# Decays, grams and block inverses of the gated DeltaNet by head pairs beside the key and value blocks, with the masks on the decays made by DVE

## The chip, the cores and the metric

One Trainium2 chip, all 8 cores, one launch. The sequence of 16 meta tokens and 1024 tokens is causal, so each core computes keys and values for everything up to its own 128 tokens (left-padded to the same 1040 rows on every core) and the output of its own 128 tokens only. No core talks to another. The time is that of the slowest core in microseconds. An engine works through its own queue in order: TensorE (PE) multiplies matrices into PSUM, DVE (VectorE), ACT (ScalarE) and POOL (GpSimd) work elementwise, SP issues DMAs. They wait for each other by semaphores.

## The reference

A decoder block: layer norm; a mixer of a causal pooling branch and a chunked gated DeltaNet; a residual and layer norm; a product-key expert layer; layer norm. The part that matters here, per head and per chunk of 64 tokens (17 chunks, 8 heads; q, k and v come from a projection, a causal convolution of 4 taps and silu):

```python
gcum = jnp.cumsum(gch, axis=-1)
diff = gcum[..., :, None] - gcum[..., None, :]
decay = jnp.where(causal, jnp.exp(jnp.where(causal, diff, 0.0)), 0.0)
kb = kc * bc[..., None]
a_mat = jnp.where(strict, jnp.einsum('nbhid,nbhjd->nbhij', kb, kc) * decay, 0.0)
rhs = jnp.concatenate([vc * bc[..., None], kb * jnp.exp(gcum)[..., None]], axis=-1)
sol = lax.linalg.triangular_solve(eye + a_mat, rhs, left_side=True, lower=True, unit_diagonal=True)
```

The kernel calls `k k^T` of a head and chunk its gram, `exp(diff)` its decay, their masked product times -beta/|k|^2 the matrix A, and inverts `I + A` by blocks: 16x16 blocks first (15 rounds, row by row, for all blocks of all chunks and heads at once), then 32 and 64.

## The kernel before

Phases follow each other with a barrier of all engines between them.

`embed_norm_phase` (ln0) makes the normalised, transposed input in two fp32r parts, `hT_hi` and `hT_lo`, and the logits of beta and g, in pieces of 260 columns (`PIECE`).

`keys_values_phase` (kv) makes 16 blocks of 128 columns, 8 heads of keys, then 8 of values. SP loads a block's weights (512 KB, two buffers), ACT rounds them (`hi_part`), DVE takes the rest (`lo_part`), TensorE multiplies 8 steps of 12 matmuls (3 products of the parts, 4 pieces of 260 columns, 4 banks of PSUM, two sets), ACT copies the sums out (`take`), DVE convolves (`convolve`, 4 instructions of 1040 columns), ACT applies silu into `KT` or `VT`. Y and C have two buffers each. The first block also makes `beta` and `g` for all chunks (`logit_rows`, and a chain of small ACT and DVE instructions). The last block goes piece by piece.

`own_phase` multiplies 20 blocks of weights (`OWN_KINDS`: pool, q, z) with the core's own 144 columns, then 8 blocks of gates. Beside them run, by groups of two chunks and 8 heads: `decays` (POOL product `gd`, TensorE L741 with `upper`, ACT exp L791), `gram` (TensorE L752), the weights of A (DVE L910 to L917), the product of decay and mask on POOL (L698), A on DVE (L903), its store to DRAM (`store_a`, L649, layout `whole`: two halves of 64 rows of 256 values), the gather of its 16x16 blocks from there (`gather`, L657, rows of 16 values), and after the last block the 15 rounds on DVE (L924, L925). At the start the DRAM image of Z is filled with zeros (L675); at the end the inverted blocks are scattered into it (L693). SP issues all of these DMAs and all loads of weights, in one order: from the block with index 9 on, a load, a store, sometimes a gather. Each weight load waits until TensorE has used the buffer (4 buffers), each store waits for its A.

`delta_phase` loads A and Z chunk by chunk in a ring of four (L1022, L1023), joins the inverse and runs the recurrence over 17 chunks. The phases behind it (mix, experts) have no part in the change; the experts' gathers of table rows fill the last third of the span.

## Time and profile before

| | us |
|---|---|
| median of 3 runs (1044.69 to 1049.51) | 1046.24 |
| profiled execution, whole | 1049.25 |
| its span, slowest core | 1047.6 |
| ln0 | 0 to 61.4 |
| kv | 61.4 to 254.85 |
| own: blocks | 255.6 to 375.0 |
| own: gates, Z stores | 375.0 to 406.8 |
| delta | 406.8 to 562 |
| mix, experts | 563 to 1047.6 |

Over the span PE is busy for 822.1 us (78%), DVE 556.8 (53%), POOL 314.8 (30%), ACT 237.4 (23%). The span is from the first to the last instruction of a core; the whole execution is 1.65 us longer. The table's borders are read from the timeline: the last instruction of a phase and the first of the next. A busy share says how long an engine worked, not what it waited for; the bracket at the end of a timeline row says that: idle us ahead of it, and who ended the idling.

### The profile page before, as it was taken

The numbers are of one execution on the slowest core, as the hardware profiler recorded it, in microseconds if no ns is written. First come the engines' busy times: TensorE is split into PE (matmuls) and PEld (weight loads), VectorE is DVE, ScalarE is ACT, GpSimd is POOL, SyncE is SP. The second block draws the span as 40 slices with busy tenths as digits, with TensorE's granted clock in tenths as the row PEclk, the third lists the DMA queues.
The fourth block names the chain that finished last, engine by engine and source line by source line (L and its number), as shares of the span: only waits on it lengthen the run. The fifth ranks groups of instructions, "written<-read, shape, count | busy, mean of one in ns | idle before, by whom it ended". The sixth has DMA issues, their size and how long they took to land. (4 is left out here: it accounts for less than half of the span.)

```text
span 1047.6 us, 14249 instructions; the slowest of 8 cores (1035.9 to 1047.6 us)
## 1 busy us (share of the span) xinstructions
PE 822.1 (78%) x5588; PEld 600.6 (57%) x5588; DVE 556.8 (53%) x1167; ACT 237.4 (23%) x508; POOL 314.8 (30%) x292
## 2 busy tenths in 40 slices
PE   1599999997785595899988979887767667676676
PEld 0489999997575484788885459432323223232232
DVE  5835544545475171476664137647373747464444
ACT  2533222232211022223322012412121212111111
POOL 4700000002221002688981004343434333233320
PEclk9999999999988597799998878877888888998889
DMA  5111111111943544111146936999999999999995
GB/s 185 60 44 41 41 41 61 41 62 53 191 161 103 170 159 92 43 33 41 35 160 236 323 137 221 341 332 343 336 342 342 335 345 333 336 345 334 339 338 190
DMA packets 58056, 200.68 MB, mean 192 GB/s; under 512 B 22390, under 2 KB 31222, under 8 KB 40070
## 3 DMA queue, kind: packets, MB, share of 16 engines
q0 software_dynamic: 18432, 134.23, 37.5%
q1 hardware_dynamic: 39558, 65.55, 20.8%
q8 instruction: 45, 0.74, 0.3%
q14 instruction: 21, 0.17, 0.1%
HBM read 194.21 MB, written 5.55 MB: 191 GB/s over the span
## 5 line engine op out<-in xcount | busy, mean ns | idle before, releaser
L1510 PE MATMUL peer_acc<-peer_rows,peer_diag 128*128 128x512 f32 x176 | 94.4, 697 | 37.2 <-ACT peer_diag L1550 37.0
L1510 PE MATMUL peer_acc<-kT,peer_diag 128*128 128x512 f32 x168 | 92.0, 697 | 34.8 <-ACT peer_diag L1550 34.8
L1510 PE MATMUL peer_acc<-vT,peer_diag 128*128 128x512 f32 x168 | 91.8, 696 | 32.0 <-ACT peer_diag L1550 32.0
L1510 PEld LDWEIGHTS peer_acc<-peer_rows,peer_diag 128*128 128x128 f32 x176 | 38.6, 225 | 92.9 <-issue 47.1
L1510 PEld LDWEIGHTS peer_acc<-kT,peer_diag 128*128 128x128 f32 x168 | 36.7, 226 | 88.8 <-ACT peer_diag L1550 45.0
L1510 PEld LDWEIGHTS peer_acc<-vT,peer_diag 128*128 128x128 f32 x168 | 36.7, 224 | 84.7 <-issue 44.0
L1602 DVE SCALAR_TENSOR_TENSOR peer_rows<-peer_rows,h_own 128x1024 f32<-128x1024 f32 x44 | 53.3, 1224 | 54.4 <-DMA peer_rows<-in_peer_uv,peer_idx 54.3
L1472 POOL DMA_INDIRECT peer_rows<-in_peer_uv,peer_idx x44 | 49.3, 1120 | 101.1 <-PE peer_acc L1510 82.6
L1602 DVE SCALAR_TENSOR_TENSOR vT<-vT,h_own 128x1024 f32<-128x1024 f32 x42 | 51.2, 1227 | 50.2 <-DMA vT<-in_peer_uv,peer_idx 50.0
L1602 DVE SCALAR_TENSOR_TENSOR kT<-kT,h_own 128x1024 f32<-128x1024 f32 x42 | 51.1, 1225 | 49.7 <-DMA kT<-in_peer_uv,peer_idx 49.6
L437 PE MATMUL kv_m<-hT_hi,kv_wl 128*128 128x260 f32 x480 | 77.4, 283 | 0.0
L437 PE MATMUL kv_m<-hT_hi,kv_wh 128*128 128x260 f32 x480 | 77.0, 282 | 0.0
L437 PE MATMUL kv_m<-hT_lo,kv_wh 128*128 128x260 f32 x480 | 77.0, 282 | 0.0
L1545 ACT ACTIVATE peer_gelu<-peer_hid 128x4 f32<-128x4 f32 (+2 forms) x36 | 7.4, 205 | 278.0 <-DVE vT L1602 97.2
L1472 POOL DMA_INDIRECT kT<-in_peer_uv,peer_idx x42 | 46.7, 1112 | 72.8 <-PE peer_acc L1510 68.0
L1472 POOL DMA_INDIRECT vT<-in_peer_uv,peer_idx x42 | 44.2, 1051 | 80.2 <-PE peer_acc L1510 71.6
L437 PEld LDWEIGHTS kv_m<-hT_hi,kv_wl 128*128 128x128 f32 x480 | 66.0, 188 | 0.0
L437 PEld LDWEIGHTS kv_m<-hT_hi,kv_wh 128*128 128x128 f32 x480 | 65.9, 189 | 0.0
L512 DVE SCALAR_TENSOR_TENSOR kv_c<-kv_y,kv_taps,kv_c 128x1040 f32<-128x1040 f32 (+1 forms) x57 | 64.5, 1131 | 2.0
L437 PEld LDWEIGHTS kv_m<-hT_lo,kv_wh 128*128 128x128 f32 x480 | 65.4, 188 | 0.0
L699 POOL MEMSET own_eps<- 128x1 f32 x1 | 0.1, 101 | 193.3 <-POOLq L97 193.3
L760 PE MATMUL own_m<-hT_win,w_own 128*128 128x144 f32 x160 | 31.0, 365 | 24.3 <-DMA w_own<-in_w_own 19.5
(327 smaller groups left out, 1512.2 us busy)
## 6 DMA issues: line engine op xcount, KB each, us to landing
w_kv<-in_w_kv SPq DMA_DIRECT2D x16, 512.0 KB, 3.6
own_wg<-in_w_gates SPq DMA_DIRECT2D x8, 1024.0 KB, 6.5
w_own<-in_w_own SPq DMA_DIRECT2D x10, 512.0 KB, 7.4
...
```

Source lines behind the costliest of these rows:

```text
L437: last = nc.tensor.matmul(M[u][:, c, 0:PIECE], w[:, b, :], k[h][:, b, c * PIECE:(c + 1) * PIECE], start=b == 0 and w is WH[u] and h == "hT ...
L512: ins = nc.vector.scalar_tensor_tensor(out=c, in0=y[:, j:j + size], scalar=taps[:, n, j:j + 1], in1=c, op0=ALU.mult, op1=ALU.add)
L699: pool.memset(eps[:], L2_EPS).then_inc(sig["setup"], 1)
L760: last = nc.tensor.matmul(M[n % 2][:, 0:WIN], W[n % BUFS][:, b, :], k["hT_win"][:, b, :], start=b == 0, stop=b == DB - 1)
L1472: nc.gpsimd.indirect_dma_start(ROWS[s % RING], None, io["peer_uv"], bass.IndirectOffsetOnAxis(ap=IDX[:, s:s + 1], axis=0)).then_inc(rows_i ...
L1510: last = nc.tensor.matmul(ACC[:, c, :], DIAG[s % DIAGS][:], ROWS[s % RING][:, D + c * 512:D + (c + 1) * 512], start=False, stop=s == SLOTS ...
L1545: nc.scalar.activation(GEL[:, mine.start:mine.stop], HID[:, mine.start:mine.stop], ACT.Gelu).then_inc(sig["gelu"], 1)
L1602: stt(out=u, in0=u, scalar=1.0, in1=k["h1"][:], op0=ALU.mult, op1=ALU.mult, accum_out=HID[:, s:s + 1]).then_inc(sig["dot"], 1)
```

## The change

- ln0 and kv: three pieces of 348, 348 and 344 columns instead of four of 260 (72 matmuls a block instead of 96), which leaves two banks of PSUM free (`X`). One weight buffer (`KV_BUFS`), one Y, one C; DVE's order in an iteration is `lo_part` of block n+2, then `convolve(n)`.
- Decays, grams and A move from own to kv, by pairs of heads m = 0 to 3 and, in each pair, three parts of 6, 6 and 5 chunks. The decays of pair m stand in block 2m+2 ahead of its steps 5, 6, 7, its grams in block 2m+3 ahead of steps 2, 4, 6. One buffer A serves product, exp, mask and A in place; POOL makes the next pair's product when the store has landed. DVE applies the mask (`em`), POOL the last factor.
- The zero fill stands on SP's queue ahead of the second weight load; `store_a` and `gather` go by pairs; the rounds run on DVE in iterations 11 to 14.
- own: 6 weight buffers, 4 gate buffers, all gate loads behind the block loads; the Z blocks are stored from ACT's queue, four DMAs ahead of each of the first five takes; ln and exps for be and ub come first. SP loads A and Z of the first four chunks of delta at the end of own instead of at the start of delta.

```diff
+DELTA_RING = 4
 QUERY_TILES = 2
 ALPHA = 2.0 ** 0.25
 LN_EPS, RMS_EPS, L2_EPS = 1e-5, 1e-6, 1e-6
 LOWEST = -3.0e38
-PIECES = 4
-PIECE = T // PIECES
+BOUNDS = (0, 348, 696, T)
+PIECES = len(BOUNDS) - 1
+PARTS_16 = (range(0, 6), range(6, 12), range(12, N_CHUNKS))
+KV_BUFS = 1
...
+    decay_block = {2 * m + 2: m for m in range(PAIRS)}
+    gram_block = {2 * m + 3: m for m in range(PAIRS)}
+    DECAY_AT, GRAM_AT = (5, 6, 7), (2, 4, 6)
+    rounds_at = {11: range(1, 8), 12: range(8, 11), 13: range(11, 14), 14: range(14, BLK)}
...
+        Y, C = ph.sb("y", [P, TAPS - 1 + T]), ph.sb("c", [P, T])
...
+        decay_bank = lambda m, i: X[(6 * m + i) % 2]
+        gram_bank = lambda m, i: X[(6 * m + SUBS + i) % 2]
...
+            def store_a(m):
+                sp.wait_ge(sig["a"], SUBS * (m + 1))
+                for e in range(2):
+                    sp.dma_start(pair_half(io["a_skewed"], m, e), A[rows(e)]).then_inc(a_stored, 16)
+
+            def gather(m):
+                sp.wait_ge(a_stored, 32 * (m + 1))
+                for s in range(SLOTS_16):
+                    sp.dma_start(lanes(AB, s, m), blocks_of(io["a_skewed"], s, m)).then_inc(gathered, 16)
+
             sp.dma_start(taps[:], io["kv_taps"].rearrange("p (n j) -> p n j", j=TAPS)).then_inc(consts_in, 16)
             for e in range(2):
-                rows = slice(e * CHUNK, (e + 1) * CHUNK)
-                sp.dma_start(rate[rows, :], row_bcast(io["a_log"][e], CHUNK)).then_inc(consts_in, 16)
-                sp.dma_start(dtb[rows, :], row_bcast(io["dt_bias"][e], CHUNK)).then_inc(consts_in, 16)
-            for n in range(2, N):
-                sp.wait_ge(sig["wl"], n - 1)
+                sp.dma_start(rate[rows(e), :], row_bcast(io["a_log"][e], CHUNK)).then_inc(consts_in, 16)
+                sp.dma_start(dtb[rows(e), :], row_bcast(io["dt_bias"][e], CHUNK)).then_inc(consts_in, 16)
+            sp.wait_ge(sig["consts"], 4)
+            sp.dma_start(io["z_skewed"].rearrange("(c p w) -> p c w", p=P, w=SKEWED // P),
+                         ZERO.unsqueeze(1).to_broadcast([P, N_CHUNKS, SKEWED // P])).then_inc(zeroed, 16)
+            for n in range(KV_BUFS, N):
+                sp.wait_ge(sig["wl"], n)
                 load_block(sp, k, io, "w_kv", n)
-                if n == N - 1:
-                    for i in range(len(k["w_own"])):
-                        load_block(sp, k, io, "w_own", i)
+                if n - 6 in (0, 2, 4, 6):
+                    store_a((n - 6) // 2)
+                if n - 7 in (0, 2, 4, 6):
+                    gather((n - 7) // 2)
+            for i in range(len(k["w_own"])):
+                load_block(sp, k, io, "w_own", i)
+            sp.wait_ge(zeroed, 16)
...
+            pool.wait_ge(sig["g"], 1)
+            for e in range(2):
+                nc.gpsimd.tensor_copy(GH[rows(e), :, :, e], k["g"][rows(e)]).then_inc(sig["g_half"], 1)
+                pool.wait_ge(sig["g_half"], 1 + e)
+            pool.wait_ge(sig["ba_t"], 1)
+            for m in range(PAIRS):
+                if m:
+                    pool.wait_ge(a_stored, 32 * m)
+                for i in range(SUBS):
+                    mul(part(i), masked(k["c_lower"], i), factor(k["g"], m, i)).then_inc(sig["gd"], 1)
+                for i in range(SUBS):
+                    pool.wait_ge(sig["a1"], SUBS * m + i + 1)
+                    mul(part(i), part(i), factor(bk, m, i)).then_inc(sig["a"], 1)
...
+            def decays(m, i):
+                pe.wait_ge(sig["gd"], SUBS * m + i + 1)
+                if i == 2:
+                    pe.wait_ge(sig["e"], SUBS * m + 1)
+                elif m:
+                    pe.wait_ge(sig["a1"], SUBS * m - 1 + i)
+                elif i == 0:
+                    pe.wait_ge(sig["exp"], 2)
+                    pe.wait_ge(sig["ends"], 3)
+                nc.tensor.matmul(bank(decay_bank(m, i), i), k["upper"][:], part(i), start=True, stop=True).then_inc(sig["d_raw"], 1)
+
+            def gram(m, i):
+                if i == 0:
+                    pe.wait_ge(sig["silu"], 2 * (2 * m + 2))
+                if i < 2:
+                    pe.wait_ge(sig["e"], SUBS * m + 2 + i)
+                else:
+                    pe.wait_ge(sig["a1"], SUBS * m + 1)
+                for j, c in enumerate(PARTS_16[i]):
+                    for e in range(2):
+                        kt = k["KT"][:, c, 2 * m + e, :]
+                        last = nc.tensor.matmul(gram_bank(m, i)[rows(e), j * CHUNK:(j + 1) * CHUNK], kt, kt, start=True, stop=True)
+                last.then_inc(sig["gram_raw"], 1)
...
+                    if n == 1 and b == 3:
+                        sums()
+                    if n in decay_block and b in DECAY_AT:
+                        decays(decay_block[n], DECAY_AT.index(b))
+                    if n in gram_block and b in GRAM_AT:
+                        gram(gram_block[n], GRAM_AT.index(b))
...
             def take(n):
                 act.wait_ge(sig["mm"], n + 1)
-                if n >= 2:
-                    act.wait_ge(sig["c"], n - 1)
-                nc.scalar.copy(pieces(Y[n % 2][:, TAPS - 1:]), banks(n % 2)).then_inc(sig["y"], 1)
+                if n:
+                    act.wait_ge(sig["c"], n)
+                nc.scalar.copy(Y[:, TAPS - 1:TAPS - 1 + BOUNDS[2]].rearrange("p (a b) -> p a b", a=2), M[n % 2][:, 0:2, 0:size_of(0)]).then_inc(sig["y"], 1)
+                nc.scalar.copy(Y[:, TAPS - 1 + BOUNDS[2]:], M[n % 2][:, 2, 0:size_of(2)]).then_inc(sig["y"], 1)
...
+                if n + 1 in decay_block:
+                    m = decay_block[n + 1]
+                    for i in range(SUBS):
+                        act.wait_ge(sig["d_raw"], SUBS * m + i + 1)
+                        exp(part(i), bank(decay_bank(m, i), i)).then_inc(sig["e"], 1)
...
+            def weigh(m, i):
+                dve.wait_ge(sig["gram_raw"], SUBS * m + i + 1)
+                g, dg = bank(gram_bank(m, i), i), DG[:, 0:len(PARTS_16[i])]
+                ch.step(stt(out=dg, in0=g, scalar=L2_EPS, in1=masked(diagonal, i), op0=ALU.add, op1=ALU.mult))
+                ch.step(nc.vector.tensor_reduce(norm_sq[:, span(i), m], dg, AX.X, ALU.add))
+                ch.step(nc.vector.reciprocal(bk[:, span(i), m], norm_sq[:, span(i), m]))
+                stt(out=bk[:, span(i), m], in0=bk[:, span(i), m], scalar=-1.0, in1=k["beta"][:, span(i), m], op0=ALU.mult, op1=ALU.mult).then_inc(sig["bk"], 1)
+                dve.wait_ge(sig["bk"], SUBS * m + i + 1)
+                dve.wait_ge(sig["em"], SUBS * m + i + 1)
+                tt(part(i), g, part(i), ALU.mult).then_inc(sig["a1"], 1)
+
+            def rounds(which):
+                for r in which:
+                    ch.step(tt(TMP[:, :, 0:r, 0:r], BZ[:, :, 0:r, 0:r], AB[:, :, r, 0:r].unsqueeze(2).to_broadcast([P, SLOTS_16, r, r]), ALU.mult))
+                    nc.vector.tensor_reduce(BZ[:, :, 0:r, r], TMP[:, :, 0:r, 0:r], AX.X, ALU.add).then_inc(sig["rows"], 1)
+                    dve.wait_ge(sig["rows"], r)
...
             for n in range(N - 1):
-                convolve(n)
                 if n + 2 < N:
                     lo_part(n + 2)
+                convolve(n, 0, T, 2 * (n + 1))
+                if n + 1 in gram_block:
+                    for i in range(SUBS):
+                        weigh(gram_block[n + 1], i)
+                if n == 0:
+                    dve.wait_ge(sig["sums"], 1)
+                    sums = lambda j: X[0][:, j * NC:(j + 1) * NC].rearrange("p (c m) -> p c m", m=PAIRS)
+                    nc.vector.tensor_copy(cum[:], sums(0)).then_inc(sig["ends"], 1)
+                    nc.vector.tensor_copy(ks[:], sums(1)).then_inc(sig["ends"], 1)
+                    dve.wait_ge(sig["ends"], 2)
+                    tt(ks[:], ks[:], cum[:], ALU.subtract).then_inc(sig["ends"], 1)
+                if n + 1 in decay_block:
+                    m = decay_block[n + 1]
+                    for i in range(SUBS):
+                        dve.wait_ge(sig["e"], SUBS * m + i + 1)
+                        tt(part(i), part(i), masked(k["c_lower"], i), ALU.mult).then_inc(sig["em"], 1)
+                if n == 1:
+                    dve.wait_ge(sig["consts"], 5)
+                    ch.step(nc.vector.tensor_copy(BZ[:], ID16.unsqueeze(1).to_broadcast([P, SLOTS_16, BLK, BLK])))
+                if n in rounds_at:
+                    if rounds_at[n][0] == 1:
+                        dve.wait_ge(gathered, 16 * SLOTS_16 * PAIRS)
+                        dve.wait_ge(a_stored, 32 * PAIRS)
+                    rounds(rounds_at[n])
...
+def pair_half(t, m, e):
+
+    return bass.AP(tensor=t.tensor, offset=e * (SKEWED // 2) + m * CHUNK, ap=[[PAIRS * CHUNK, CHUNK], [SKEWED, N_CHUNKS], [1, CHUNK]])
...
-    AHEAD, BUFS = len(k["w_own"]), 4
-    GATE, GBUFS = 256, 3
+    AHEAD, BUFS = len(k["w_own"]), 6
+    GATE, GBUFS = 256, 4
...
             for n in range(BUFS, N):
                 sp.wait_ge(sig["mm"], n - BUFS + 1)
                 load_block(sp, k, io, "w_own", n)
-                if 0 <= n - STORE_LAG < len(groups):
-                    store_a(n - STORE_LAG)
-                if n in gathers_at:
-                    gather(gathers_at[n])
-                if n % 4 == 3 and n // 4 <= GBUFS:
-                    load_gates(n // 4 - 1)
-            gather(SLOTS_16 - 1)
-            for g in range(GBUFS, GATES):
+            for g in range(GATES):
                 load_gates(g)
-            sp.wait_ge(zeroed, 16)
-            sp.wait_ge(sig["rows"], BLK - 1)
-            for s in range(SLOTS_16):
-                for m in range(PAIRS):
-                    sp.dma_start(blocks_of(io["z_skewed"], s, m), lanes(BZ, s, m)).then_inc(z_stored, 16)
             sp.wait_ge(z_stored, 16 * SLOTS_16 * PAIRS)
+            for c in range(DELTA_RING):
+                load_inverse(sp, k, io, c)
...
-            act.wait_ge(sig["ends"], 1)
-            exp(ks[:], ks[:]).then_inc(sig["exp"], 1)
-            exp(CD[:].rearrange("p c h -> p (c h)"), GR[0][:, 2 * NC:4 * NC]).then_inc(sig["exp"], 1)
+            nc.scalar.activation(lnr[:], lnr[:], ACT.Ln).then_inc(sig["ln"], 1)
+            act.wait_ge(sig["ln_half"], 2)
+            exp(be[:], be[:]).then_inc(sig["ln"], 1)
+            exp(ub[:], lnr[:]).then_inc(sig["ln"], 1)
             for n, kind in enumerate(OWN_KINDS):
+                if n < SLOTS_16:
+                    for m in range(PAIRS):
+                        act.dma_start(blocks_of(io["z_skewed"], n, m), lanes(BZ, n, m)).then_inc(z_stored, 16)
...
+def load_inverse(sp, k, io, c):
+
+    q = c % DELTA_RING
+    sp.dma_start(k["AN"][q][:], whole(io["a_skewed"], c)).then_inc(k["a_in"][q], 16)
+    sp.dma_start(k["ZT"][q][:], whole(io["z_skewed"], c)).then_inc(k["z_in"][q], 16)
```

## Rows read from the trace of the kernel before

**Rows 1.** Stretches: start:end, length, busy us (records) by engine, clock, DMA share, GB/s.
```profile
101.00:182.00 81.00, 81.00 (x677) 81.00 (x676) 41.25 (x35) 21.97 (x29) 0.00 (x0) 1.00 0.15 47
...
322.00:375.00 53.00, 27.98 (x132) 26.38 (x133) 14.50 (x39) 4.31 (x17) 2.53 (x2) 0.65 0.43 125
375.00:403.00 28.00, 27.75 (x130) 24.06 (x128) 18.36 (x33) 9.15 (x18) 0.00 (x0) 1.00 0.69 203
...
416.00:427.00 11.00, 8.29 (x80) 7.55 (x78) 2.61 (x6) 1.22 (x3) 5.00 (x5) 0.51 0.14 49
...
575.00:593.00 18.00, 17.32 (x37) 7.50 (x36) 3.11 (x5) 0.59 (x1) 0.00 (x0) 0.81 0.99 321
```

**Rows 2.** Timeline (start us, us, engine, line, what), kv stage, ACT and TensorE.
```profile
89.80 1.03 ACT L453 COPY kv_y<-kv_m 128x1040 f32<-128x1040 f32 x1 [3.47 <-PE kv_m L437]
...
150.07 0.64 PE L437 MATMUL kv_m<-hT_hi,kv_wh 128*128 128x260 f32 x4
...
250.70 0.28 PE L337 MATMUL kv_m<-hT_hi,kv_wl 128*128 128x260 f32 x1
```

**Rows 3.** Timeline, own stage's last block, gates, inversion.
```profile
372.95 2.23 PE L760 MATMUL own_m<-hT_win,own_w 128*128 128x144 f32 x16
375.01 17.43 PE L786 MATMUL own_mg<-own_wg,hT_win 128*128 128x256 f32 x80
...
390.44 1.33 DVE L925 TENSOR_REDUCE own_z_blocks<-own_row_products 128x75 f32<-128x1125 f32 x1
```

**Rows 4.** Timeline, start of delta.
```profile
415.50 2.71 SPq L1023 DMA_DIRECT2D delta_zt<-z_skewed  x1
415.51 1.12 PE L1082 MATMUL delta_bt<-delta_zt,delta_m 128*64 128x64 f32 x16 [6.74 <-DMA delta_zt<-z_skewed]
```

**Rows 5.** Timeline, the zero fill and the block behind it.
```profile
260.10 0.39 SPq L675 DMA_DIRECT2D z_skewed<-own_zero  x1
...
284.12 4.21 PE L760 MATMUL own_m<-hT_win,w_own 128*128 128x144 f32 x16 [4.24 <-DMA w_own<-in_w_own]
```

**Rows 6.** Timeline, kv stage, DVE, and its tail.
```profile
76.06 0.23 DVE L537 TENSOR_TENSOR g<-g,kv_rate 128x68 f32<-128x68 f32 x1
79.42 0.76 DVE L510 TENSOR_SCALAR kv_c<-kv_y,kv_taps 128x1040 f32<-128x1040 f32 x1 [3.13 <-ACT kv_y L453]
80.22 3.98 DVE L512 SCALAR_TENSOR_TENSOR kv_c<-kv_y,kv_taps,kv_c 128x1040 f32<-128x1040 f32 x3
86.37 1.23 DVE L503 TENSOR_TENSOR kv_wl<-w_kv,kv_wh 128x1024 fp32r<-128x1024 f32 x1 [2.17 <-ACT kv_wh L447]
...
252.81 1.54 DVE L512 SCALAR_TENSOR_TENSOR kv_c<-kv_y,kv_taps,kv_c 128x260 f32<-128x260 f32 x3
...
254.38 0.47 ACT L494 ACTIVATE vT<-kv_c 128x320 f32<-128x320 f32 x1 [0.95 <-DVE kv_c L512]
```

**Rows 7.** DMA issues on SP (ns min/median/max), and packets from 400 to 406 us.
```profile
L693 SPq DMA_DIRECT2D z_skewed<-own_z_blocks x20: 297/492/1744, 392.9 to 403.8; - x20
...
L657 SPq DMA_DIRECT2D own_a_blocks<-a_skewed x20: 325/1276/4251, 301.2 to 369.0; - x20
...
DMA packets 5280, 0.33 MB, mean 55 GB/s; under 512 B 5280, under 2 KB 5280, under 8 KB 5280
```

**Rows 8.** Timeline, own stage, pieces that move: TensorE, DVE, POOL.
```profile
265.26 1.02 PE L741 MATMUL own_decay<-own_gd,const_upper 128*128 128x512 f32 x2
...
278.73 1.15 PE L752 MATMUL own_mg<-kT 128*64 128x64 f32 x32
...
279.24 0.42 DVE L910 SCALAR_TENSOR_TENSOR own_norms<-own_gram,own_diagonals 128x256 f32<-128x256 f32 x1
...
290.38 0.68 DVE L910 SCALAR_TENSOR_TENSOR own_norms<-own_mg,own_diagonals 128x512 f32<-128x512 f32 x1
...
272.94 1.04 POOL L698 TENSOR_TENSOR own_gd<-const_c_lower,g 128x512 f32<-128x512 f32 x1 [0.83 <-PE own_decay L741]
```

**Rows 9.** Page, part 2: GB/s in 40 slices of the span.
```profile
GB/s 185 60 44 41 41 41 61 41 62 53 191 161 103 170 159 92 43 33 41 35 160 236 323 137 221 341 332 343 336 342 342 335 345 333 336 345 334 339 338 190
```

More of the change, by code:

```diff
@@ L407, in logit_rows @@
                 pe.wait_ge(sig["ba_rows"], 1)
-                for i, chunks in enumerate(parts):
-                    for j, c in enumerate(chunks):
-                        for e in range(2):
-                            last = nc.tensor.matmul(M[1][e * CHUNK:(e + 1) * CHUNK, i, ROWS_AT + j * 16:ROWS_AT + (j + 1) * 16], ba[:, c * CHUNK:(c + 1) * CHUNK],
-                                                    k["ident"][0:16, 0:16], start=True, stop=True)
-                last.then_inc(sig["ba_t"], 1)
@@ L536, in _ @@
             ch.step(nc.vector.tensor_scalar(rate[:], rate[:], -1.0, None, ALU.mult))
-            ch.step(tt(k["g"][:], k["g"][:], per_chunk(rate), ALU.mult))
+            tt(k["g"][:], k["g"][:], per_chunk(rate), ALU.mult).then_inc(sig["g"], 1)
+            dve.wait_ge(sig["g"], 1)
+            for e in range(2):
+                ch.mark(nc.vector.tensor_copy(diagonal[rows(e)], k["ident"][rows(e), rows(e)]))
+            dve.wait_ge(sig["setup"], 4)
             for n in range(N - 1):
-                convolve(n)
```

359 lines of the change are left out of this document (131 added, 228 removed).

## The prediction

> **What bounds the kernel now.** I read the slices of the page, then the stretches, then the timeline engine by engine. Three stages matter. The key and value stage ends at 254.85 us [rows 6]; TensorE is busy in every microsecond of it at 2.4 GHz, while DVE works half the time, POOL never, and the DMA engines 15% [rows 1]. A block of 96 matmuls takes 96x0.120 = 11.52 us [rows 1, 2]. The own stage (255.6 to 406.8) is the other way round: from 322 to 375 TensorE is busy half the time at a mean clock of 0.65 [rows 1], since its weights stand on SP's queue behind the stores and gathers of the decay work. Then come the gates, 28.3 us without a gap, beside which DVE inverts the 16x16 blocks (30 instructions, the last one at 390.44 [rows 3]), then the scattered stores of Z until about 406, then delta, whose first product waits 6.74 us for Z [rows 4]. So what bounds the own stage is queues, and the change moves work from there under a stage that has no free TensorE time. From 407 on nothing but the first loads changes.
>
> **Working, by stages.** All in the time of the profiled execution (1049.25 us, 3.0 above the median of the runs). T(n) is the end of kv block n on TensorE; before, T(0)=78.3, T(1)=89.8 (ACT's take [rows 2]), T(9)=182, T(15)=251.
>
> *Length of a block.* The matmuls of 260 columns follow each other every 0.120 us (four take 0.64, one 0.28 [rows 2]): 260/2.4 = 0.108 and 11 ns more. 72 of 348 or 344 columns cost, if the 11 ns are per instruction, 48x0.156+24x0.154 = 11.2 us; if they grow with the columns, 11.5 (no gain); if they vanish as for the gates, 10.6: there a record of 256 columns takes 17.4/80 = 0.217 us [rows 3], and 2x256/2.4 is 0.213 (an f32 product shows as two records, each as long as two passes). I take 11.15 (1.39 for each of 8 steps), the nearest shape.
>
> *Start.* The zero fill of Z now stands on SP's queue ahead of the weights of block 1. Before, it was issued at 260.10, and the weight load right behind it let TensorE go on at 284.12, 23.6 us after its issue [rows 5]. Now the fill goes out at about 64.6 (after POOL's memsets: 3 us from 61.4), so block 1's weights land near 88; before they were there at 64. ACT splits them (1.0), DVE too (1.23 [rows 6]): TensorE starts block 1 at 90.4 instead of 78.3. The chain for g, which ended at 76.3 [rows 6], 5.2 us after the logits were read, sits behind the same split: g at 96.3, its halves by POOL at 97.1, the sums in block 1 at 97.6. TensorE has meanwhile done 3 steps, at half clock: after the 4.24 us wait at 284 a block took 4.21 instead of 2.23 us [rows 5, 3]. One us for the sums, five steps of 1.39: T(1)=105.5, **+15.7**. Bounds: +3 (the load passes the fill) and +19.
>
> *Decay blocks 2, 4, 6, 8.* Three matmuls of 384, 384 and 320 columns; 512 took 1.02 with its drain [rows 8], 0.85 at the gates' pace, so 0.64+0.64+0.55. The third waits for the first exp, which is behind take (1.1), split (1.0), DVE's split (1.23), convolution (4.75 from 79.42 on [rows 6]), silu (1.3) and a table load (1.28). For m=0 that is T(1)+12.0, so block 2 takes 14.1. For m=1..3 there is a round trip: POOL makes the next product for the decays only when A of the pair before is stored. DVE ends that pair's weighing about 0.5 us into the decay block (below), POOL multiplies (0.8; 512 took 1.04 [rows 8]), SP comes to the stores after the next weight load, 4.0 us into the block. Two stores of 1088 runs of 256 B, issued in 1.2 each (512 runs took 0.49 [rows 7]) and moved at the rate of the Z stores, also many short runs (5280 packets in 6 us at half load [rows 7]), land at about 9. POOL 0.8: TensorE has its operand at 9.9 and wants it after five steps, at 7.0. **Stall 2.9**, block 15.9. Bounds: at the 2.7 us per 128 KB of the loads of A and Z [rows 4], 557 KB need 11.6 us and the stall is 7 longer; landed by 6, it is nothing.
>
> *Gram blocks 3, 5, 7, 9.* 16 products took 1.08 us (1.15 with the drain [rows 8]), so the parts of 12, 12 and 10 take 0.81, 0.81, 0.68. Per part DVE makes product with the diagonal, sum, reciprocal, factor, product. 256 elements cost 0.42, 512 cost 0.68 [rows 8], 384 then 0.55: 3x0.55+0.2+0.17 = 2.1 us with gaps. It starts after the convolution, at 8.3; the third gram wants its bank after six steps, at 10.0, and has it at 10.5. Block 14.0; DVE ends at 14.4.
>
> Blocks 2 to 9: 14.1+3x15.9+4x14.0 = 117.8 against 8x11.52 = 92.2: **+25.6**, of which the moved matmuls are some 16.
>
> *Blocks 10 to 15.* 6x11.15 against 69: **-2.1**. The masks by DVE (0.55 each, three a pair) end before the next block wants DVE: nothing on the path; without that cover 12x0.55 = 6.6.
>
> *Tail.* The rounds of the inversion go to DVE in blocks 11 to 14 (4.1, 3.6, 5.6, 5.1 us; 30 instructions, the last of 1.33 [rows 3]). Iteration 13 has 1.2+4.75+5.6 = 11.6, begun at 2.3: it ends 2.8 us late, then 4.75+5.2, and only 12.8 us into the last block can DVE convolve that block's three pieces, 2.25 each (260 columns: 0.35 and 1.54 for three [rows 6]). With a silu that ends at T(15)+8.9; before at T(15)+3.9 [rows 2, 6]. **+5.0**. The own stage begins at 255.6+44.2 = 299.8.
>
> *Own stage, blocks.* No decays, grams, stores of A or gathers. TensorE: 2.06 us a block and 0.3 for mix or sums; six weight buffers, 0.524 MB in 2.4 us is 218 GB/s, where the last third of the span shows some 340 [rows 9]. ACT now does ln and two exps with two table loads first (4 us), then issues 4 scattered stores ahead of each of its first five takes, 0.49 us each [rows 7]: take of block 4 at 18. TensorE can't start block 6 before it. 14x2.45 = 34.3, 1.5 for the slow start: 54 us against 119.4 (255.6 to 375.0). **-65.4**. Bounds: 48 (ACT holds nothing) and 70 (each store takes ACT as long as a gather took SP, 1.28 [rows 7]: 20x0.8 = 16 more).
>
> *Gates.* 28.3 as before; all loads come late, but four buffers begin 14 us ahead. *End of stage.* The Z stores are long done, but SP must issue eight loads of A and Z behind the last gate load, which it issues 13.8 us into the gates. They move one per 2.7 us; the last is issued some 19 us later, after the last gate. **+2.1** (3.5 us after the last gate before, 5.6 now; 0 to +6 more).
>
> *Delta start.* Z is there; the first product comes 4.2 us into the stage (POOL's memsets 2.9, mask 1.25) instead of 8.7. **-4.5**.
>
> Sum: 15.7+25.6-2.1+5.0-65.4+2.1-4.5 = -23.6: 1025.7 for the profiled run, **1023** as a median.
>
> **A rule beside the rows.** The loads of A and Z run at 49 GB/s on 0.14 of the DMA engines' time [rows 1]. The Trainium skill ("DMA: Bandwidth & Descriptors", Why a DMA increments its semaphore by 16 and not by 1) says that a copy uses the largest number of engines up to 16 that divides the slowest dimension of both sides. By that rule `whole`, whose slowest dimension is 2, has two engines, which the share bears out, and `pair_half`, with 64, would have sixteen: the short stall, and not the 7 us more; no row shows a transfer of that form.
>
> **Rivals.** (a) *The store round trip decides* (ends on the slower side). If `pair_half` moves at the rate of `whole`, each of three decay blocks waits 7 us more, and after 10 us of waiting TensorE restarts at half clock for some 6 us (3.1 lost, as at 284): 3x10 = 30, so 1053. It turns the sign from 8 us a pair. For it: it is the rate of every store and load of A in the trace. Against: the Z stores went over all engines [rows 7]. Chance 0.09. (b) *ACT is held by its stores*: the queues are full of weights just then, as when a gather took 1.28: +16, 1039. Against: the Z stores beside the last gate loads took 0.49. Chance 0.18. (c) *The fill does not hold the weights*, -12: 1011. Against: the row at 284. Chance 0.11. (d) *The stores land in time and a block shrinks to 10.6*: -9 and -8, 1006 to 1014. Chance 0.12. (e) *The own stage's clock falls*: after 575 TensorE's f32 work ran at a mean clock of 0.81, while the gates had 1.00 [rows 1]; on 65 us of matmuls +15, 1038. Chance 0.08. (f) The move does nothing, the kv stage lengthening by as much as the own stage shrinks: it needs +68 where I have +44, 1047, and no row gives it but (a) with a longer wait. 0.02.
>
> **Numbers.** Forecast 0.40, for 1015 to 1032. The range, 1008 to 1041, takes in (b), (c) and (e) and part of (d); outside stand (a), (f) and the rest. Within 0.5% of before (what a measurement can hardly tell from nothing) is 1041.0 to 1051.5. Faster: forecast, (c), (d) and most of (b) and (e), 0.82; same 0.08; slower 0.10.
>
> **What would show it.** Right: DVE and POOL busy in the kv stage; TensorE idle some 12 us ahead of block 1, with the weights' DMA behind it; about 3 us ahead of the first decay product of pairs 1 to 3, released by POOL; the last silu 9 us after the last kv matmul; own blocks every 2.4 us from the seventh on without a wait for weights; delta near 388. Wrong: no wait ahead of block 1; waits of 10 us at the decays; own blocks of 3 us and more released by ACT or DMA; a kv stage longer by less than 30 or more than 55 us.

## The result, and the profile after

The changed kernel takes 1042.09 us (median of 20 runs) where the kernel before, run beside it, takes 1049.57. Some runs of either kernel fall in a state that is some per cent slower, 6 of these 20, so the ratio, 0.9906 with a 95% interval of 0.9877 to 0.9936, is taken from the other runs, whose median is 1038.8 for the changed kernel. It is faster by some 10 us, in the direction forecast and less than half the size (23.6). 1042.09 stands 1.1 us outside the forecast range; 0.9906 of 1046.24, the median from which the forecast started, is 1036.4 and stands inside. The profiled execution took 1034.57 us and its cores span 1023.4 to 1032.7 (before: 1035.9 to 1047.6).

First the page of the changed kernel: span, engines, slices.

```profile
span 1032.7 us, 13461 instructions; the slowest of 8 cores (1023.4 to 1032.7 us)
...
PE 795.9 (77%) x5186; PEld 580.3 (56%) x5186; DVE 550.7 (53%) x1169; ACT 251.0 (24%) x534; POOL 319.0 (31%) x297
...
DMA  5263122213208771011156939999999999999995
GB/s 168 61 69 83 41 46 66 60 35 75 75 3 224 237 266 38 24 35 39 36 175 234 325 130 314 333 344 330 343 339 340 336 338 341 335 329 343 336 330 195
```

PE's busy time fell by 26 us (822.1 before), DVE's by 6, and the span by 15: nothing that the shares tell says where. The slices say a little: the last third is as before [rows 9], and one slice of 3 GB/s (the last key and value block and its tail) and one of 38 GB/s stand on either side of the own stage. The second is the end of the gates, and it comes back below.

The stages need the timeline. I took one instruction of each border on all eight cores; the table has their median for T(1), in us from the span's start, and below it the differences of the medians. The right column is the forecast's term.

| | before | after | change | forecast |
|---|---|---|---|---|
| T(1), take of kv block 1 | 89.2 | 102.2 | +13.0 | +15.7 |
| T(1) to T(9) | 92.2 | 126.5 | +34.3 | +25.6 |
| T(9) to last silu | 72.9 | 76.0 | +3.1 | +2.9 |
| last silu to own take 19 | 119.5 | 59.3 | -60.2 | -65.4 |
| to last gate | 27.8 | 27.6 | -0.2 | 0 |
| to first instruction of delta | 4.2 | 7.7 | +3.5 | +2.1 |
| to first product of delta | 8.6 | 4.2 | -4.4 | -4.5 |
| from there to the mix stage | 147.2 | 147.9 | +0.7 | 0 |
| sum, at the mix stage | 561.6 | 551.4 | -10.2 | -23.6 |

The sum is what the timed ratio says, 1% of 1046. Of the 13.4 us between it and the forecast, 8.7 lie in blocks 2 to 9 and 5.2 in the own blocks; the other rows together lie 0.5 on the good side.

The start, core 3, timeline (start, us, engine, line; in brackets the idle time and who ended it; SPq, ACTq: a DMA issue by that engine):

```profile
62.85 0.57 SPq L427 DMA_DIRECT2D z_skewed<-qT  x1
63.47 23.56 SPq L359 DMA_DIRECT2D w_kv<-in_w_kv  x2
...
84.37 1.04 ACT L547 CAST kv_wh<-w_kv 128x1024 fp32r<-128x1024 f32 x1 [20.00 <-DMA w_kv<-in_w_kv]
...
86.73 1.23 PE L535 MATMUL kv_m<-hT_hi,kv_wh 128*128 128x348 f32 x3 [9.23 <-DVE kv_wl L612]
```

The fill goes out at 62.85 and the weights of block 1 behind it at 63.47. ScalarE can split them only at 84.37, TensorE starts block 1 at 86.73, and while both transfers run the DMA engines move 2.18 and 0.52 MB in some 21 us, 130 GB/s on the mean. That is rows 5 over again in another place.

A decay block with its round trip (pair 1, block 4), the same core:

```profile
130.78 0.73 POOL L442 TENSOR_TENSOR room<-room,qT 128x320 f32<-128x320 f32 x1 [1.04 <-DVE room L635]
...
133.09 1.22 DVE L612 TENSOR_TENSOR kv_wl<-w_kv,kv_wh 128x1024 fp32r<-128x1024 f32 x1 [2.38 <-ACT kv_wh L547]
...
134.71 1.37 SPq L415 DMA_DIRECT2D a_skewed<-room  x2
...
137.45 0.63 PE L535 MATMUL kv_m<-hT_hi,kv_wl 128*128 128x348 f32 x3
...
140.69 2.32 POOL L442 TENSOR_TENSOR room<-const_c_lower,g 128x384 f32<-128x384 f32 x3 [9.18 <-DMA a_skewed<-room]
...
141.59 0.91 PE L493 MATMUL kv_x<-room,const_upper 128*128 128x384 f32 x2 [3.50 <-POOL room L442]
...
143.64 1.07 PE L535 MATMUL kv_m<-hT_hi,kv_wl 128*128 128x348 f32 x3
144.51 1.48 PE L493 MATMUL kv_x<-room,const_upper 128*128 128x384 f32 x2
...
146.96 0.64 PE L535 MATMUL kv_m<-hT_hi,kv_wl 128*128 128x348 f32 x3
```

A is whole at 131.51 (130.78 and 0.73). The store leaves at 134.71: SP first waits for DVE's low part (ends 134.31) and issues the weight load that this frees. The store lands at 140.6, and TensorE's 3.50 us of waiting are there, with POOL as releaser. Then come rows that no term of the forecast has: three matmuls take 1.03 to 1.07 us where they took 0.63, until 146.5. The stretches of core 3 (start:end, length, busy us and records by PE, PEld, DVE, ACT, POOL, granted clock, DMA share, GB/s) show the clock:

```profile
116.00:131.00 15.00, 15.00 (x146) 14.14 (x145) 12.99 (x22) 4.48 (x6) 1.90 (x3) 1.00 0.12 37
131.00:150.00 19.00, 15.50 (x82) 14.19 (x82) 7.41 (x8) 6.31 (x10) 2.84 (x4) 0.91 0.25 57
150.00:164.00 14.00, 14.00 (x140) 13.15 (x139) 11.43 (x20) 4.09 (x7) 2.00 (x3) 1.00 0.25 49
164.00:184.00 20.00, 15.32 (x78) 13.84 (x77) 7.41 (x8) 5.89 (x9) 2.74 (x4) 0.83 0.24 55
```

In the gram blocks the clock is whole, in the decay blocks of pairs 1 and 2 its mean is 0.91 and 0.83: after the wait TensorE ran at 1.2 GHz for some 3.4 us of the 19 and 6.8 of the 20 (the missing 0.09 and 0.17 of the stretches, doubled).

The clock did not fall after every such wait. Block 8 on core 0 and on core 1, the first decay product and the stretch of the block:

```profile
208.45 0.91 PE L493 MATMUL kv_x<-room,const_upper 128*128 128x384 f32 x2 [3.28 <-POOL room L442]
198.00:215.00 17.00, 13.72 (x81) 12.74 (x80) 7.41 (x8) 6.01 (x10) 2.86 (x4) 1.00 0.28 65
```
```profile
204.72 1.65 PE L493 MATMUL kv_x<-room,const_upper 128*128 128x384 f32 x2 [3.27 <-POOL room L442]
194.00:214.00 20.00, 16.73 (x84) 15.08 (x83) 7.42 (x9) 6.17 (x10) 3.05 (x4) 0.83 0.22 55
```

The waits are equal, the blocks take 16.8 and 19.3 us. Blocks 4, 6 and 8 of eight cores are 24 cases, with waits of 3.1 to 4.7 us (mean 3.6). In five the clock stayed at 1.00, after waits of 3.12 to 3.49, and the block without its wait took 13.5 us in each. In the other 19 it fell, after waits from 3.06 on, and the block without its wait took 15.0 to 16.4. So the wait and the clock can be priced apart: the clock cost 1.5 to 2.9 us where it fell, 1.6 on the mean of all 24. What decides between the two cases no run here shows.

Over eight cores block 2, without a round trip, takes 13.4 us, blocks 4, 6 and 8 take 18.0, 19.9 and 17.8, the gram blocks 14.3 to 14.4.

The own stage's first blocks:

```profile
307.25 2.84 SPq L359 DMA_DIRECT2D own_w<-in_w_own  x4
...
311.80 0.68 SPq L783 DMA_DIRECT2D own_pool_scale<-in_pool_scale  x1
...
318.95 4.21 PE L820 MATMUL own_m<-hT_win,w_own 128*128 128x144 f32 x16 [8.29 <-DMA own_pool_scale<-in_pool_scale]
...
325.73 3.67 ACTq L856 DMA_DIRECT2D z_skewed<-z_blocks  x4
...
329.50 0.28 ACT L869 COPY own_xp<-own_m 128x144 f32<-128x144 f32 x1 [3.41 <-issue]
...
330.48 3.56 ACTq L856 DMA_DIRECT2D z_skewed<-z_blocks  x3
...
334.09 0.28 ACT L863 COPY own_yq<-own_m 128x144 f32<-128x144 f32 x1 [4.04 <-issue]
```

These are rows of core 3. Two holds follow each other. TensorE waits after block 0 (8.29 us here, 6.2 to 8.3 on the eight cores), and ScalarE behind it, for four small loads (taps, norm gain, pool weights, scale), which stand on SP's queue behind four block loads; then the takes of blocks 3 and 4 are late behind ScalarE's own issues, which name themselves as the wait. From block 6 on a block takes 2.2 us and no weights are waited for.

The end of the stage:

```profile
394.97 2.85 SPq L974 DMA_DIRECT2D an<-a_skewed  x1
397.86 2.85 SPq L975 DMA_DIRECT2D zt<-z_skewed  x1
...
401.97 1.09 PE L1089 MATMUL delta_bx<-const_ident,kT 128*128 128x128 f32 x4 [7.50 <-PEq L100]
```

The last gate is over at 394.5; SP issues until 400.7, and the phase ends only then.

### The profile page after: what moved, and what is told of

It reads as the page before. It is cut to its first block and busy times, and to the rows that moved or that the text cites. A ratio compares the mean times of both kernels' runs of the same rounds, so it can differ in the third digit from the quotient of the medians.

```text
span 1032.7 us, 13461 instructions; the slowest of 8 cores (1023.4 to 1032.7 us)
## 1 busy us (share of the span) xinstructions
PE 795.9 (77%) x5186; PEld 580.3 (56%) x5186; DVE 550.7 (53%) x1169; ACT 251.0 (24%) x534; POOL 319.0 (31%) x297
## 5 line engine op out<-in xcount | busy, mean ns | idle before, releaser
L1512 PE MATMUL peer_acc<-vT,peer_diag 128*128 128x512 f32 x168 | 90.3, 686 | 34.0 <-ACT peer_diag L1552 34.0
L535 PE MATMUL kv_m<-hT_hi,kv_wh 128*128 128x348 f32 x360 | 83.4, 340 | 9.2 <-DVE kv_wl L612 9.2
L1604 DVE SCALAR_TENSOR_TENSOR peer_rows<-peer_rows,h_own 128x1024 f32<-128x1024 f32 x44 | 53.5, 1225 | 57.2 <-DMA peer_rows<-in_peer_uv,peer_idx 57.1
L535 PE MATMUL kv_m<-hT_lo,kv_wh 128*128 128x348 f32 x360 | 77.9, 325 | 0.0
L535 PE MATMUL kv_m<-hT_hi,kv_wl 128*128 128x348 f32 x360 | 77.8, 325 | 0.0
L1474 POOL DMA_INDIRECT vT<-in_peer_uv,peer_idx x42 | 47.3, 1126 | 79.6 <-PE peer_acc L1512 73.7
L535 PEld LDWEIGHTS kv_m<-hT_hi,kv_wh 128*128 128x128 f32 x360 | 61.6, 192 | 14.0 <-DVE kv_wl L612 9.5
L621 DVE SCALAR_TENSOR_TENSOR kv_c<-kv_y,kv_taps,kv_c 128x1040 f32<-128x1040 f32 (+2 forms) x54 | 64.6, 1197 | 1.9
L535 PEld LDWEIGHTS kv_m<-hT_hi,kv_wl 128*128 128x128 f32 x360 | 61.9, 192 | 0.0
L535 PEld LDWEIGHTS kv_m<-hT_lo,kv_wh 128*128 128x128 f32 x360 | 61.9, 192 | 0.0
L612 DVE TENSOR_TENSOR kv_wl<-w_kv,kv_wh 128x1024 fp32r<-128x1024 f32 x16 | 19.6, 1225 | 63.7 <-ACT kv_wh L547 63.6
L1219 DVE COPY delta_v_rows<-delta_bt 128x512 f32<-128x512 f32 x17 | 11.7, 691 | 62.0 <-POOL delta_x L1040 34.0
## 6 DMA issues: line engine op xcount, KB each, us to landing
vT<-in_w_branches SPq DMA_DIRECT2D x1, 4096.0 KB, 21.1
mix_w_out<-in_w_out SPq DMA_DIRECT2D x1, 4096.0 KB, 17.8
```

The costliest lines, as they stand in the source:

```text
L535: last = nc.tensor.matmul(M[u][:, c, 0:size_of(c)], w[:, b, :], k[h][:, b, BOUNDS[c]:BOUNDS[c + 1]], start=b == 0 and w is not wl and h == ...
L612: tt(WL[n % 2][:], W[n % KV_BUFS][:], WH[n % 2][:].bitcast(F32), ALU.subtract).then_inc(sig["wl"], 1)
L621: ins = stt(out=c, in0=y[:, j:j + size], scalar=taps[:, n, j:j + 1], in1=c, op0=ALU.mult, op1=ALU.add)
L1219: nc.vector.tensor_copy(VR[u][:], bt[:]).then_inc(sig["vr"], 1)
L1474: nc.gpsimd.indirect_dma_start(ROWS[s % RING], None, io["peer_uv"], bass.IndirectOffsetOnAxis(ap=IDX[:, s:s + 1], axis=0)).then_inc(rows_i ...
L1512: last = nc.tensor.matmul(ACC[:, c, :], DIAG[s % DIAGS][:], ROWS[s % RING][:, D + c * 512:D + (c + 1) * 512], start=False, stop=s == SLOTS ...
```

## The experiments

Each edit is made in the changed kernel. Ratios are to the kernel before, run beside them; the changed kernel's is 0.9906. The other columns are differences of medians over the cores, as above. For the difference between two ratios the intervals allow some 0.0035, or 4 us, so below that I go by the stages.

| | ratio, 95% | T(1) | T(1) to T(9) | own blocks |
|---|---|---|---|---|
| changed kernel | 0.9906 (0.9877 to 0.9936) | 102.2 | 126.5 | 59.3 |
| e3_store_first | 0.9763 (0.9742 to 0.9784) | 101.3 | 112.3 | 60.5 |
| e2_fill_pieces | 0.9795 (0.9769 to 0.9821) | 89.3 | 129.6 | 58.0 |
| e1_consts_first | 0.9905 (0.9885 to 0.9925) | 101.5 | 126.3 | 58.3 |
| e4_z_stores_pool | 0.9867 (0.9846 to 0.9888) | 101.7 | 128.2 | 57.1 |
| e8_consts_and_pool | 0.9803 (0.9784 to 0.9822) | 100.1 | 127.3 | 49.7 |
| e6_four_buffers | 0.9868 (0.9849 to 0.9887) | 101.5 | 126.8 | 57.9 |
| e5_masks_pool | 0.9906 (0.9887 to 0.9924) | 103.3 | 127.1 | 59.5 |
| e7_inverse_halves | 0.9855 (0.9835 to 0.9876) | 101.5 | 128.6 | 58.9 |
| c1_three | 0.9635 (0.9613 to 0.9657) | 90.3 | 112.3 | 57.3 |
| c2_five | 0.9502 (0.9483 to 0.9520) | 89.9 | 114.2 | 49.0 |

**Stores of A ahead of the weight load.**

```diff
             for n in range(KV_BUFS, N):
+                if n - 6 in (0, 2, 4, 6):
+                    store_a((n - 6) // 2)
                 sp.wait_ge(sig["wl"], n)
                 load_block(sp, k, io, "w_kv", n)
-                if n - 6 in (0, 2, 4, 6):
-                    store_a((n - 6) // 2)
```

> Changed kernel with each store of A issued ahead of the weight load of the same step on SyncE's queue: in the changed kernel A is whole at 131.5 us, and the store leaves only at 134.7 us, behind the wait for the previous weights' low part (DVE ends it at 134.3) and the load's own issue. Theory A (the decay blocks of pairs 1 to 3 are long by the wait of POOL for the store, and by TensorE's half clock after the stall that it makes): the store leaves 3 us earlier and lands 3 to 4.5 us earlier, TensorE's stall at the first decay product goes from 3.5 us to 0 to 0.5, the clock is not lowered, and blocks 4, 6 and 8 take 13.5 to 14.5 us instead of 19.9, 17.8 and 18; takes 1 to 9 take 23 to 27 us over the kernel before instead of 34; program 8 to 13 us shorter than the changed kernel (ratio 0.978 to 0.983). Theory B (the length is that of the decay work itself on ScalarE, DVE and POOL): blocks 4, 6 and 8 stay above 17 us although the store lands earlier. Theory C (the late store only moves the weight load's landing): the blocks gain the stall and lose 1 to 2 us each in ScalarE waits for w_kv.

Measured 0.9763, 15 us under the changed kernel, and more than A's upper end. From T(1) to T(9) it takes 20 us more than the kernel before, where A had 23 to 27. Blocks 4, 6 and 8 take 13.8 us on every core. Block 4 of this kernel, core 4, by the timeline, and its stretch in the columns used above:

```profile
131.82 1.39 SPq L415 DMA_DIRECT2D a_skewed<-room  x2
...
137.09 4.03 POOL L442 TENSOR_TENSOR room<-const_c_lower,g 128x384 f32<-128x384 f32 x3 [5.29 <-DMA a_skewed<-room]
...
138.68 0.91 PE L493 MATMUL kv_x<-room,const_upper 128*128 128x384 f32 x2 [0.33 <-POOL room L442]
```
```profile
131.00:150.00 19.00, 18.67 (x130) 17.38 (x129) 10.57 (x11) 9.11 (x13) 4.76 (x4) 1.00 0.33 61
```

The store lands 5.3 us after its issue (6.0 in the changed kernel), at 137.1. TensorE waits 0.33 us, and its clock stays at 2.4 GHz. 13.8 less that wait is 13.5, the length that the five blocks with a whole clock had without theirs. So waits of 3.1 to 4.7 us, with the clock that fell behind most of them, cost 4 to 6 us a block by the medians (2.8 to 6.5 in single blocks); B and C are out.

**Zero fill in four pieces.**

```diff
+    ZEROS_AT = {2: (0, 4), 3: (4, 8), 4: (8, 12), 5: (12, N_CHUNKS)}
...
-            sp.dma_start(io["z_skewed"].rearrange("(c p w) -> p c w", p=P, w=SKEWED // P),
-                         ZERO.unsqueeze(1).to_broadcast([P, N_CHUNKS, SKEWED // P])).then_inc(zeroed, 16)
+            zeros = lambda c0, c1: sp.dma_start(io["z_skewed"].rearrange("(c p w) -> p c w", p=P, w=SKEWED // P)[:, c0:c1],
+                                                ZERO.unsqueeze(1).to_broadcast([P, c1 - c0, SKEWED // P])).then_inc(zeroed, 16)
...
                 load_block(sp, k, io, "w_kv", n)
+                if n in ZEROS_AT:
+                    zeros(*ZEROS_AT[n])
```

> Changed kernel with the zero fill of the Z scratch cut into four pieces, one behind each weight load of key and value blocks 2 to 5, instead of one transfer ahead of the load of block 1. Theory A (the fill holds w_kv of block 1 for about 13 us): TensorE starts block 1 some 12 to 14 us earlier, so that the take of block 1 falls back to about 89 us from 102; the blocks 2 to 5 keep their length, since a load has some 7 us of slack in a block of 11.4 us or more; program 11 to 14 us shorter than the changed kernel (ratio 0.977 to 0.980 to the kernel before). Theory B (the start is late for the gram, decay or logit work and not for the fill): take of block 1 stays at 100 to 102 us. Theory C (the fill's 2.2 MB cost wherever they are): the start gains 13 us and blocks 2 to 5 lose as much in weight waits.

T(1) came back to 89.3, A's number, and blocks 2 and 3 keep their length. From T(1) to T(9) it takes 3.1 more, where C wanted 13; the ratio is 11.6 us better. The 3.1 lie in the decay blocks (block 4 takes 19.2 us and not 18.0, block 8 19.4 and not 17.8), and single cores there lie between 16.5 and 20.4 in either kernel: the clock fell in 21 of 24 such blocks here and in 19 of 24 there. It is gone when the stores go first (c1_three: 112.3 from T(1) to T(9)).

**Small loads first.** The four `dma_start` of taps, onorm, pool weights and scale stand ahead of the loop that loads `w_own` blocks 2 to 5.

> Changed kernel with the four small loads of the own stage (taps, norm gain, pool weights, pool scale) issued ahead of the four block loads. Theory A (the 8.3 us that TensorE and ScalarE idle after own block 0 is the small loads queued behind 2 MB of weights, which the step from four buffers to six added): block 1 starts about 2 to 5 us after block 0 instead of 12, the own blocks take 50 to 54 us instead of 59.3, and the program is 6 to 9 us shorter than the changed kernel (0.991 of the kernel before becomes about 0.983 to 0.985). Theory B (the blocks are held by the arrival of their weights, so a load put ahead of them only moves the wait): the wait at block 1 shrinks but waits of as much appear at blocks 2 to 5 with a w_own load as releaser, own blocks 57 to 60 us, no change of the program beyond 2 us. Theory C (ScalarE's issues of the Z stores are the limit): own blocks 55 to 58 us, with ScalarE's takes late at blocks 1 to 4.

Nothing by the ratio, 1.0 us in the own blocks. TensorE's wait ahead of block 1 fell, to 0.4 to 3.1 us, but the blocks are not the 50 to 54 us that A says, since another wait took its place (core 1, timeline):

```profile
315.92 5.94 ACTq L856 DMA_DIRECT2D z_skewed<-z_blocks  x4
...
315.94 2.85 PE L820 MATMUL own_m<-hT_win,w_own 128*128 128x144 f32 x16 [2.14 <-DMA own_pool_scale<-in_pool_scale]
...
321.91 0.28 ACT L869 COPY own_xp<-own_m 128x144 f32<-128x144 f32 x1 [7.38 <-PE own_m L820]
```

Four issues on ScalarE now take 5.94 us, while SP issues weight loads beside them; the twenty take 17.2 to 21.1 us on a core, where they took 12.5 to 14.0. The take of block 1 is ready at 318.8 and comes at 321.91. The row names TensorE, which had been done for 3 us: what held the take is the issue above it. C's mechanism, at B's price.

**Z stores on POOL's queue**, alone and with the small loads first.

```diff
-                if n < SLOTS_16:
-                    for m in range(PAIRS):
-                        act.dma_start(blocks_of(io["z_skewed"], n, m), lanes(BZ, n, m)).then_inc(z_stored, 16)
...
+            for s in range(SLOTS_16):
+                for m in range(PAIRS):
+                    pool.dma_start(blocks_of(io["z_skewed"], s, m), lanes(BZ, s, m)).then_inc(z_stored, 16)
```

> Changed kernel with the twenty stores of the inverses' blocks on POOL's queue, not on ScalarE's ahead of the own takes. Theory C (ScalarE's issues hold the takes of own blocks 1 to 4: in the changed kernel the take of block 3 comes 3.41 us and that of block 4 4.04 us late behind issues, and when the small loads went first the same lateness moved to block 1, with four issues of 5.94 us): takes O01 to O05 take 2 to 2.5 us apart, the own blocks take 3 to 6 us less than 59.3, the wait of 8 us at block 1 stays. Theory B (the rings of all 16 engines are full of stores of 16-element lines and of weights; who issues is no matter): own blocks within 1.5 us of 59.3, with the waits now on w_own loads. Theory D (stores issued by POOL's software are slower, and the last lands after the gates): load of the inverses late, delta start later by 2 us or more.

> Changed kernel with both edits of the own stage: small loads first, Z stores on POOL's queue. The first alone gave 1.9 us of the 59.3 of the own blocks, with ScalarE's issues as the new wait. Theory C (two holds in a row, each covering the other): own blocks 49 to 53 us, 6 to 10 us less than the changed kernel. Theory B (bytes and descriptors on the DMA engines set the pace of blocks 1 to 5, 2 MB of weights and 20 stores): 56 to 58 us, and PE's waits name weight loads.

The added lines stand in POOL's program. Alone: takes 2.2 us apart from block 2 on, as C has it, but the gap between takes 0 and 1 stays (12.0 us, 10.6 in the changed kernel) and the own blocks gain 2.2, less than C's 3 to 6. Together: 49.7 us, 9.6 less than the changed kernel, where the single edits gave 1.0 (by the table's medians; the expectation says 1.9) and 2.2. So each hold covered the other. Core 2 of the pair:

```profile
307.68 12.97 POOL L800 DMA_DIRECT2D z_skewed<-z_blocks  x20 [0.28 <-issue]
...
314.05 3.49 PE L823 MATMUL own_m<-hT_win,w_own 128*128 128x144 f32 x16 [2.83 <-DMA own_pool_scale<-in_pool_scale]
...
319.96 2.13 PE L823 MATMUL own_m<-hT_win,own_w 128*128 128x144 f32 x16
```

POOL spends 12.97 us on the twenty stores and nobody waits for it. D did not come: the gates end 10.8 us earlier too.

**Four weight buffers** (`AHEAD, BUFS = len(k["w_own"]), 4`), as before the change.

> Changed kernel with four weight buffers in the own stage, as the kernel before has, so that two block loads (1 MB) stand ahead of the small loads and not four. Theory A (the small loads wait for the bytes ahead of them): the wait of TensorE at block 1 falls from about 8.3 us to 4 to 6 us, but ScalarE's issues of the Z stores then hold blocks 1 to 4, as they did when the small loads went first: own blocks 57 to 61 us, program within 2 us of the changed kernel (ratio 0.989 to 0.993). Theory B (six buffers are what lets the blocks run at 2.2 to 2.5 us): waits on weight loads from block 5 on, own blocks 64 us or more, ratio 0.995 or more. Theory C (the small loads are slow by their lines of 4 to 16 bytes): the wait stays at 8 us.

The wait at block 1 is 3.65 us on core 7 and 2.4 to 5.1 on the eight cores, somewhat less than A's 4 to 6; the takes of blocks 3 and 4 are late by 3.20 and 4.64 us behind issues, as A has it. The ratio, 0.9868, is a little under A's range, the own blocks 57.9 within it. The two buffers that the change added bring nothing; I had put the block rate down to them.

**Masks back to POOL.** In POOL's program `mul(part(i), part(i), masked(k["c_lower"], i))` behind a wait on the exp, and no such product on DVE.

> Changed kernel with the masks on the decays given back to POOL (three products of 0.84, 0.84 and 0.73 us for each pair of heads) from DVE (0.56, 0.56 and 0.49 us). Theory A (the engine of the masks is off the path, since POOL is idle behind the exps and the gram block comes 5 us later): no change beyond 1 us, blocks as in the changed kernel. Theory B (DVE's place in the block bounds it: the mask that waits for the exp holds DVE's next low part): decay blocks 1 to 2 us shorter, program 4 to 8 us shorter. Theory C (POOL beside DVE is slower by contention, or its masks delay the gram product): decay or gram blocks 1 us or more longer each.

0.9906, the changed kernel's own ratio, and 127.1 us from T(1) to T(9) for 126.5: A, as far as runs that tell 4 us apart can say. The edit that the change is named for moves nothing that can be measured.

**Loads of A and Z in halves.**

```diff
-    sp.dma_start(k["AN"][q][:], whole(io["a_skewed"], c)).then_inc(k["a_in"][q], 16)
-    sp.dma_start(k["ZT"][q][:], whole(io["z_skewed"], c)).then_inc(k["z_in"][q], 16)
+    for tile, src, landed in ((k["AN"][q], io["a_skewed"], k["a_in"][q]), (k["ZT"][q], io["z_skewed"], k["z_in"][q])):
+        for e in range(2):
+            sp.dma_start(tile[e * CHUNK:(e + 1) * CHUNK], half_of(src, c, e)).then_inc(landed, 16)
...
+def half_of(t, c, e):
+
+    return bass.AP(tensor=t.tensor, offset=c * SKEWED + e * (SKEWED // 2), ap=[[PAIRS * CHUNK, CHUNK], [1, PAIRS * CHUNK]])
```

> Changed kernel with each load of A and Z for the delta rule cut into two transfers, one for each head of a pair, whose slowest dimension is 64 rows (in the changed kernel it is 2 halves). Theory A (a transfer whose slowest dimension is 2 runs on two engines, so that 128 KB take 2.85 us, at 44 to 47 GB/s, and SyncE stands behind them until 400.7 us, after the last gate at 391.6): issues of about 0.4 to 0.6 us each, a rate above 150 GB/s in the stretch, the last issue before 390 us, and the delta rule starts 3 to 4 us earlier against the last gate (7.7 us becomes 4 to 4.5, as in the kernel before), program 3 to 5 us shorter. Theory B (the loads are slow by their lines of 1 KB or by what they share with the gate weights): same rate, and sixteen issues where there were eight, no gain, or up to 1 us longer.

5.3 us less by the ratio, and the gap from last gate to first delta product is 5.6 us (median of the cores) where it was 11.8; to the first instruction of delta it is 1.3, less than A's 4 to 4.5. SP's last issues here, and stretches at the end of the gates, first of the changed kernel, then two of this one:

```profile
391.40 1.21 SPq L981 DMA_DIRECT2D zt<-z_skewed  x2
```
```profile
387.00:398.00 11.00, 7.47 (x35) 6.24 (x33) 0.00 (x0) 1.15 (x3) 0.00 (x0) 1.00 0.14 45
```
```profile
383.00:394.00 11.00, 11.00 (x53) 9.68 (x52) 0.00 (x0) 1.15 (x3) 0.00 (x0) 1.00 0.70 197
389.00:392.60 3.60, 3.60 (x18) 3.19 (x17) 0.00 (x0) 0.50 (x2) 0.00 (x0) 1.00 0.43 113
```

Two halves are issued in 1.21 us where one `whole` held SP for 2.85, and the last issue ends at 392.6. A holds, but for two of its numbers: it had the last issue before 390, and a rate above 150 GB/s, which only the stretch with gate weights in it shows. The Trainium skill ("DMA: Bandwidth & Descriptors", Why a DMA increments its semaphore by 16 and not by 1) has the number of engines follow from the slowest dimension. By that rule, the trace agrees: 0.14 of the engines' time with 2, which is two engines of 16, and with 64 it is 0.70 while gate weights share the stretch and 0.43 in the last 3.6 us of the issues. That all sixteen took part these shares do not show.

**All together.** c1 has the first three, c2 all five.

> Changed kernel with three edits: small loads first, zero fill in four pieces behind the loads of blocks 2 to 5, stores of A ahead of the weight load. Their single ratios to the kernel before were 0.9905, 0.9795 and 0.9763 where the changed kernel has 0.9906. Theory A (they lie in different stretches and add): 0.991 less 0.011, less 0.014 to 0.015, less 0 to 0.002: 0.963 to 0.967, 1007 to 1011 us beside 1046. Theory B (the pieces of the fill now stand in the way of the first stores of A, or the earlier store delays the fill): 0.968 to 0.975, with blocks 4 to 6 longer than 14.4 us.

> Changed kernel with all five edits: zero fill in pieces, stores of A ahead of the weight load, small loads first, Z stores on POOL's queue, inverse loads in halves. Theory A (five holds in five stretches): the first three together gave 0.9635, where the changed kernel has 0.9906; Z stores on POOL's queue gave 10 us beside small loads first, and the halves 5 us, so 0.9635 less 0.010 less 0.005 = 0.948 to 0.952, 991 to 996 us beside 1046. Theory B (the gain ahead of the gates is given back at the start of the delta rule, since the last Z stores now land later against it): 0.953 to 0.960 with a wait of the inverse loads for z_skewed stores.

0.9635 and 0.9502, both as A says: the holds lie in different stretches and add. In c2_five TensorE waited 1.67 us in block 4 on cores 4 to 7, where the store of A landed later (the block took 15.1 us, its clock stayed at 1.00); c1_three has no such wait, and the cause stays open. c2_five takes 992.67 us beside 1046.03 for the kernel before. It beats both kernels, by 5.0% and 4.1%.

## Why the prediction was right or wrong

- **Direction, and where the time moves.** Right: the key and value stage grew by 50.4 us (forecast 44.2), the own blocks shrank by 60.2.
- **Start, +15.7.** Came as +13.0. Rival (c) is out: the cut fill gave it all back.
- **Block of 72 matmuls, 11.15.** It takes 11.36, so six blocks gave back 1.0 and not 2.1; rival (d) is out. With the tail, which then cost 4.1 and not 5.0, the sum is +3.1 for +2.9: two small misses that cancel, which is luck.
- **Decay blocks, 15.9: the step that failed most.** The round trip was placed well: operand forecast at 9.9 us into the block, measured 10.7; stall 2.9, measured 3.5 on core 3 and 3.6 on the mean. What I left out is the clock. I had the price at hand (in rows 5 a wait of 4.24 us makes a block of 4.21 from one of 2.23) and used it at the start and in rival (a), not here. After the wait TensorE ran at 1.2 GHz for 3.4 us in core 3's block 4, the second decay product came late, and so did exps and the take. The blocks took 18.6 on the mean, 8.0 us more in three. Of the 2.7 or so in each block 1.6 is the clock, 0.7 the longer wait, and 0.5 the block itself, 13.5 without any wait for the forecast's 13.0. The store-first run shows 13.8, with 0.33 of waiting left in it.
- **Gram blocks 14.0, block 2 14.1.** 14.35 and 13.4; +0.7 in all.
- **Own blocks, 54.** 59.3. The takes were to be free of the stores at 18 us; the take of block 4 came 26.5 after the last silu, 8.5 late, and the blocks behind it gave 3 back (32.8 for 35.8). Two things made it late. The sum has no term for the wait ahead of block 1, 6.2 to 8.3 us: I counted six buffers as a gain and not the 2 MB that they put ahead of the small loads. And ScalarE's issues took 14.4 us for twenty on core 3, not 9.8 (0.49 was the median of rows 7; their mean was 0.53); that is 4.6 of the 16 us of rival (b). That rival was put as the one hold; the pair of edits shows that they are two, each hiding the other.
- **End and start of delta.** +3.5 and -4.4 for +2.1 and -4.5. The eight loads were counted, at 2.7 us each where they take 2.85.
- **Rivals (a), (e), (f).** `pair_half` landed 557 KB in 5 to 6 us, not 11.6, so (a) is out. The gates kept a clock of 1.00, which puts (e) out; where the clock fell it was after waits. (f) wanted the key and value stage 68 us longer, and it grew by 50.4.
- **Range.** It left (b) and a longer decay block to count singly. Both came in part, 5 and 9 us, and 13.4 of 23.6 us were gone, more than half of the gain. That alone makes 1036.4 from 1023, within the range but past 1032, the end of the forecast proper; 1042.09 is beyond the range because the kernel before, too, measured 3.3 us more in these runs than in the three that the range starts from.
